# Expert runs of 32 tokens on four 32-column tiles in place of 64 tokens on two, in a decoder step with a 32-expert MoE

## The chip, the cores and the metric

The kernel runs on one core of one Trainium2 chip. The metric is the device time of one execution in microseconds; lower is better. The kernel before has a median of 1510.28 us over three runs (1509.3 to 1513.43).

## The reference

One layer of an autoregressive decoder for 256 prompt tokens and 8 single-token samples (264 tokens, width 1024, float32). First comes a trunk: one combined input projection, attention with forget gates (16 heads; the samples read 1024 cached positions each from pages), a causal convolution branch, a gated merge of the two, and a layer norm. Then a layer of 32 experts, a residual and a second layer norm. The change touches only the expert layer:

```python
logits = x @ w_router + b_router
top_logits, top_idx = lax.top_k(logits, 4)
top_w = jax.nn.softmax(top_logits, axis=-1)
combine = einsum('tk,tke->te', top_w, one_hot(top_idx, 32))
out = zeros_like(x)
for e in range(32):
    gu = x @ w_gate_up[e] + b_gate_up[e]                 # 1024 -> 2048
    gate = minimum(gu[:, :1024], 7.0)
    up = clip(gu[:, 1024:], -7.0, 7.0)
    act = (up + 1.0) * gate * sigmoid(1.702 * gate)
    out += combine[:, e:e+1] * (act @ w_down[e] + b_down[e])   # 1024 -> 1024
```

A token has weight zero in all but four experts, so the kernel computes each expert only on the tokens that chose it. On these inputs the router sends to experts 0 to 31 this many tokens (they sum to 264 x 4 = 1056): 56, 7, 12, 53, 10, 42, 46, 7, 25, 52, 58, 42, 37, 23, 49, 83, 27, 21, 11, 10, 21, 19, 33, 41, 9, 23, 17, 53, 14, 39, 85, 31.

## The kernel before

**Runs.** The expert layer is a loop over runs. A run is one expert and up to CAP of its tokens; CAP is 64. An expert with more tokens has several runs, one behind the other. The list of runs is made on the chip from the token counts: VectorE raises a flag per expert for each multiple of CAP that its count exceeds, adds the flags and their running sum, and writes for each place in the list the expert, which of its runs it is and the expert's number of order ("visit") into `items`. If expert 0 has further runs they stand at the end of the list, as visit 32, since its first run starts before the list is known.

**Weights.** One expert's weights are 12 chunks of 1 MiB: eight of `w_gate_up` (one for 128 rows of the input, 2048 columns) and four of `w_down` (256 rows of the inner width, 1024 columns). The buffer `ring` has 12 places of 1 MiB, so it holds exactly one expert. SyncE issues the gate/up chunks into places 0 to 7 (`load_gate_up`, whose DMA is line 350), GpSimd the down chunks into places 8 to 11 (`load_down`, line 494). Each waits until the product that read the place last has counted up `weights_used`. The count it waits for is that of the last run of the expert ahead (`first_item`), as all runs of an expert read the same places:

```python
def load_gate_up(e, i):
    for c in range(KT):
        sp.wait_ge(sem["weights_used"], (i - 1) * PLACES + (c + 1))
        load_chunk(gate_up(e, c), c)
```

The first run of all is another case: expert 0's gate/up chunks lie in places 8 to 11 and 0 to 3, and expert 1's last four chunks are loaded into places 4 to 7 before the stage begins. Expert 0's down chunks go into places 8 to 11 as soon as the first four products of expert 0 have read them.

**One run on TensorE.** A product keeps up to 64 tokens as the stationary operand, on one half of the array's columns, and streams 512 columns of weights; two products on the two halves fill two 64-column tiles. For each of eight chunks `gate_up` (line 878) runs four such products. `down` (line 898) runs four for each of four chunks. The loop is a pipeline over runs. `step(i)` runs the gate/up products of run i; between them it turns the weights of the one-hot selection of an earlier run (`turn_columns`, line 868), scatters the output of run i-2 back to the tokens (`scatter`, line 861), gathers the tokens of run i+1 (`gather_tiles`, line 827) and transposes them (`turn_tokens`, line 851). Then follow the down products of run i-1, and between the first and second of their chunks the transposes of run i's gate/up result (`turn_gate_up`, line 886).

**The other engines.** For each run ScalarE copies the gathered rows out of PSUM (line 1055), applies the first layer norm's scale and bias to the transposed tokens in eight pieces (line 1205), copies half of the gate/up result and the down result, and computes the sigmoid. VectorE copies the other half of the gate/up result (line 1647), adds the biases in four pieces (line 1657), forms the activation (line 1670), makes the one-hot selections (lines 1638, 1642) and adds the scattered outputs into the sum (line 1690). The list of runs is made in lines 1695 to 1728. SyncE and GpSimd only issue loads in this stage.

## Time and profile before

| | before |
|---|---|
| runs (us) | 1509.3, 1510.28, 1513.43 |
| profiled execution, its own time (us) | 1513.61 |
| span of the profiled execution (us) | 1512.0 |
| busy share of the span: PE, DVE, ACT, POOL | 94%, 41%, 20%, 13% |
| moved by the gate/up and input queue (q1) | 389.69 MB |
| moved by the down-weight queue (q0) | 134.23 MB |
| read from HBM, over the span | 522.83 MB, 349 GB/s |

PE is TensorE's matmuls, DVE VectorE, ACT ScalarE, POOL GpSimd, SP SyncE. Busy shares are means over the whole span, which has stages with different limits: the first 490 us or so are the trunk, the rest the expert layer. A stage is therefore read from the slices and from stretches of time of its own. PEclk is the granted TensorE clock, as a share of 2.4 GHz. A group of instructions has its count, its busy time, the mean duration of one, and the idle time just ahead of it with what ended that.

### The profile page before, as it was taken

What the parts mean: (1) busy time and instruction counts of PE and PEld (TensorE: products, weight loads), DVE (VectorE), ACT (ScalarE), POOL (GpSimd) and SP (SyncE); (2) the same over time, 40 slices, a digit from 0 to 9 for tenths busy, and PEclk for the clock granted to TensorE, in tenths of its full rate; (3) what the DMA queues carried; (4) which work ended last, traced back from release to release, by engine and by line L of the source; (5) the groups of instructions that cost most, each with busy time, mean ns of one, the idle gap of its engine ahead of it and who ended that gap; (6) DMA issues with size and microseconds to landing.
All of it is one profiled execution on the core that took longest, in us unless ns stands there. A gap on an engine that the chain in (4) does not pass through costs nothing.

```text
span 1512.0 us, 22420 instructions
## 1 busy us (share of the span) xinstructions
PE 1428.7 (94%) x6955; PEld 673.7 (45%) x6956; DVE 623.7 (41%) x1389; ACT 297.5 (20%) x746; POOL 189.2 (13%) x205
## 2 busy tenths in 40 slices
PE   8988899899999999999999999999999999999996
PEld 6766686344774333333333333333333333333333
DVE  0498868998324332232322323233232232323224
ACT  1202012444301312111211211121121121112111
POOL 1345530000000000100100010000010011001000
PEclk9999999999999899999999999999999999999998
DMA  9799986892941899999999999899999999999853
GB/s 273 234 358 373 379 288 268 318 371 96 355 161 49 326 364 418 417 418 417 418 417 417 418 417 418 321 351 418 418 418 418 417 417 417 416 418 417 349 212 140
DMA packets 148146, 526.80 MB, mean 348 GB/s; under 512 B 21317, under 2 KB 62846, under 8 KB 115323
## 3 DMA queue, kind: packets, MB, share of 16 engines
q1 hardware_dynamic: 112302, 389.69, 66.2%
q0 software_dynamic: 34816, 134.23, 22.4%
q10 hardware_dynamic: 989, 2.40, 0.4%
q8 instruction: 19, 0.31, 0.1%
q14 instruction: 20, 0.16, 0.0%
HBM read 522.83 MB, written 4.40 MB: 349 GB/s over the span
## 4 chain that ended last, share of the span: by engine, by line
PE 44%; DMA 40%; DVE 6%; SPq 3%; DVEq 3%; issue 2%; ACT 1%; POOL 0%; POOLq 0%; ACTq 0%
DMA ring<-in_w_down 23%; DMA ring<-in_w_gate_up 15%; PE pb L878 14%; PE pb L541 9%; PE pb L898 8%; PE pb L827 2%; DVEq L1338 2%; PE pb L861 2%; PE pb L634 1%; DVEq L1304 1%; DVE proj L1395 1%; PE pb L733 1%; PE pb L886 1%; DVE proj L1401 1%; SPq L266 1%
## 5 line engine op out<-in xcount | busy, mean ns | idle before, releaser
L878 PE MATMUL pb<-ring,v_nat 128*64 128x512 f32 x2176 | 512.5, 602 | 12.8 <-DMA ring<-in_w_gate_up 11.4
L878 PEld LDWEIGHTS pb<-ring,v_nat 128*64 128x64 f32 x2176 | 144.1, 137 | 279.8 <-issue 257.2
L898 PE MATMUL pb<-ring,proj 128*64 128x512 f32 x1088 | 250.4, 597 | 12.1 <-DMA ring<-in_w_down 11.3
L541 PE MATMUL pb<-xT,ring 128*128 128x264 f32 x1024 | 238.2, 395 | 17.1 <-DMA ring<-in_w_in 16.3
L541 PEld LDWEIGHTS pb<-xT,ring 128*128 128x128 f32 x1024 | 198.0, 194 | 55.9 <-issue 17.0
L494 POOL DMA_DIRECT2D ring<-in_w_down x128 | 91.5, 715 | 1015.6 <-PE pb L898 860.2
L1055 ACT COPY v_nat<-pb 128x512 f32<-128x512 f32 (+1 forms) x108 | 62.9, 585 | 645.2 <-PE pb L827 340.0
L898 PEld LDWEIGHTS pb<-ring,proj 128*64 128x64 f32 x1088 | 73.4, 136 | 158.3 <-issue 129.9
L1690 DVE TENSOR_TENSOR xT<-xT,pb 128x264 f32<-128x264 f32 x256 | 92.5, 423 | 92.8 <-PE pb L861 92.8
L1647 DVE COPY v_nat<-pb 128x512 f32<-128x512 f32 x34 | 23.5, 691 | 194.4 <-PE pb L878 194.4
L457 POOL TENSOR_TENSOR ring<-ring 128x1024 f32<-128x1024 f32 x32 | 87.0, 2725 | 88.6 <-DMA ring<-in_cache_k 41.8
L827 PE MATMUL pb<-proj,v_nat 128*64 128x512 f32 x408 | 94.7, 597 | 0.6 <-DVE v_nat L1585 0.6
L1205 ACT ACTIVATE v_nat<-pb,cpar 128x64 f32<-128x64 f32 x272 | 84.2, 423 | 1.2 <-PE pb L851 1.2
L1657 DVE TENSOR_TENSOR proj<-pb,asc 128x256 f32<-128x256 f32 x136 | 48.1, 416 | 73.7 <-PE pb L886 73.7
L1638 DVE TENSOR_SCALAR lf<-asc 128x128 f32 (+1 forms) x102 | 28.9, 338 | 117.1 <-PE pb L868 117.0
L861 PE MATMUL pb<-lf,v_nat 64*128 64x264 f32 x512 | 74.3, 409 | 0.0
L861 PEld LDWEIGHTS pb<-lf,v_nat 64*128 64x128 f32 x512 | 44.1, 186 | 55.6 <-issue 26.0
L1642 DVE TENSOR_SCALAR v_nat<-asc 128x64 f32 (+3 forms) x102 | 19.4, 246 | 118.8 <-PE pb L827 117.8
L1055 ACT COPY proj<-pb 128x264 f32 (+4 forms) x58 | 22.7, 399 | 191.9 <-PE pb L541 166.2
L1332 DVE TENSOR_REDUCE S_smp<-ring 128x1024 f32 x48 | 58.2, 1212 | 3.2 <-issue 3.2
L1670 DVE TENSOR_TENSOR proj<-proj 128x512 f32<-128x512 f32 x34 | 23.5, 692 | 85.7 <-PE pb L898 85.6
L1395 DVE SCALAR_TENSOR_TENSOR proj<-proj,cw 128x255 f32<-128x255 f32 (+14 forms) x120 | 56.0, 470 | 2.1
(304 smaller groups left out, 996.2 us busy)
## 6 DMA issues: line engine op xcount, KB each, us to landing
ring<-in_w_gate_up SPq DMA_DIRECT2D x256, 1024.0 KB, 16.7
ring<-in_w_down POOLq DMA_DIRECT2D x128, 1024.0 KB, 16.3
ring<-in_cache_k SPq DMA_DIRECT2D x64, 512.0 KB, 6.9
ring<-in_cache_v SPq DMA_DIRECT2D x64, 512.0 KB, 6.1
ring<-in_w_in SPq DMA_DIRECT2D x28, 1024.0 KB, 9.7
ring<-q_scratch SPq DMA_DIRECT2D x8, 512.0 KB, 9.3
ring<-in_w_attn_proj SPq DMA_DIRECT2D x4, 1024.0 KB, 9.3
ring<-in_w_out SPq DMA_DIRECT2D x4, 1024.0 KB, 12.2
```

Of the source, the lines that this page charges most:

```text
L457: nc.gpsimd.tensor_tensor(prodP[j % 2], ring[:, 4 + g // 2, (g % 2) * D:(g % 2 + 1) * D], qb[par], ALU.mult).then_inc(sem["prodP_full"], 1)
L494: pool.dma_start(ring[:, KT + k, :].rearrange("p (t n) -> p t n", t=2), dn_v[bass.ds(e, 1), k, :, :, :].rearrange("o p t n -> (o p) t n"))\
L541: last = mm(pb[m % 2][:, 0:TOK], w[:, k, (m % 2) * P:(m % 2 + 1) * P], src[:, k, :], start=(k == 0), stop=(k == KT - 1))
L827: last = mm(pb[3][half * CAP:(half + 1) * CAP, :], sel[:, t, :], y_rows_1[t][:, half * 512:(half + 1) * 512], start=t == 2, stop=t == 1)
L861: last = mm(pb[b][:, 0:TOK], out_sb[r, q * P:(q + 1) * P], selT[r, :], start=True, stop=True)
L878: last = mm(pb[b][half * CAP:(half + 1) * CAP, :], lhs, ring[:, place, c0:c0 + 512], start=c == 0, stop=c == KT - 1)
L898: last = mm(pb[b][half * CAP:(half + 1) * CAP, :], act_buf[:, 2 * k + t, :], ring[:, place + k, c0:c0 + 512], start=k == 0 and t == 0, sto ...
L1055: return nc.scalar.copy(out, in_)
L1205: last = nc.scalar.activation(xg[:, j, half * CAP:(half + 1) * CAP], bank(4, 4)[:, j, half * CAP:(half + 1) * CAP], ACT.Identity, bias=b_c ...
L1332: return v.tensor_reduce(S_smp[:, g, bass.ds(s * H, H)], prod.rearrange("p (h d) -> p h d", h=H), X, ALU.add)
L1395: stt(acc, proj[:, bass.ds(u0, SEQ - d)], w_d, acc, ALU.mult, ALU.add)
L1690: tt(accT[:, k, :], accT[:, k, :], pb[b][:, 0:TOK], ALU.add)\
```

## The change

CAP becomes 32. The list has 68 places in place of 64 and up to eight flags per expert. Expert 0 always has the first two runs of the list (the second may be empty), and only a third and further ones go to the end. The tokens of a run now lie on 32 columns of the array, and four products on the four 32-column tiles stand where two stood on halves. A gate/up chunk is still four products of 512 columns, now into one PSUM bank; a down chunk is eight products of 256 columns, and so is the gather. Only the last two runs keep 512-column down products, two to a row of weights, into two of the four tiles (`wide`), and their result is copied in two pieces.

```diff
-CAP = 64
+CAP = 32
...
-    LIST = 64
+    LIST = 68
     assert SEQ == 2 * P and D == 1024 and FF == D and PAGE == P and H * HD == D and NS == 8 and NPG == 8
-    assert E + N_EXTRA + 2 < LIST and CAP * 4 <= TOK <= CAP * 5
+    assert E + N_EXTRA + 2 < LIST and CAP * 8 <= TOK <= CAP * 9
...
+            proj[:, m0 + 256 * i:m0 + 256 * (i + 1)].rearrange("p (k s) -> p k s", s=CAP) for i in range(4))
+        gu_buf = proj[:, m0:m0 + 512].rearrange("p (q j s) -> p q j s", j=4, s=CAP)
...
+        selw = lf_cols[:, TOK:TOK + 4 * NT * CAP].rearrange("p (t s) -> p t s", s=4 * CAP)
 
...
+        def quarter(q):
+            return slice(q * CAP, (q + 1) * CAP)
+
+        def scattered(q, half):
+
+            part = 2 * (q % 2) + half
+            return part, q // 2
...
             for c in range(4):
-                sp.wait_ge(sem["weights_used"], 8 + (c + 1))
+                sp.wait_ge(sem["weights_used"], PLACES + 4 + (c + 1))
                 load_chunk(gate_up(1, c), c)
...
             for k in range(4):
-                pool.wait_ge(sem["weights_used"], 4 + (k + 1))
+                pool.wait_ge(sem["weights_used"], PLACES + (k + 1))
...
                 for t in tiles:
-                    for half in range(2):
-                        last = mm(pb[3][half * CAP:(half + 1) * CAP, :], sel[:, t, :],
-                                  y_rows_1[t][:, half * 512:(half + 1) * 512], start=t == 2, stop=t == 1)
+                    for q in range(4):
+                        last = mm(pb[3][quarter(q), 0:256], sel[:, t, :],
+                                  y_rows_1[t][:, q * 256:(q + 1) * 256], start=t == 2, stop=t == 1)
                 return last
...
-                for j in range(4):
+                for j in range(2):
                     last = tr(pb[4][:, j * P:(j + 1) * P], x_rows_g[:, j * P:(j + 1) * P], ident[:, :])
...
                     for half, b in enumerate(SCATTER_BANKS[q % 2]):
-                        r = slice(half * CAP, (half + 1) * CAP)
-                        last = mm(pb[b][:, 0:TOK], out_sb[r, q * P:(q + 1) * P], selT[r, :], start=True, stop=True)
+                        part, c = scattered(q, half)
+                        r = quarter(part)
+                        last = mm(pb[b][:, 0:TOK], out_sb[r, c * P:(c + 1) * P], selT[r, :], start=True, stop=True)
                     last.then_inc(sem["scatter_mm"], 1)
```

The products of one run, on TensorE:

```diff
                 pe.wait_ge(full[place], loaded(place, visit_no))
-                lhs = xg[:, c % 4, c // 4 * CAP:(c // 4 + 1) * CAP]
-                for b in range(2):
-                    for half in range(2):
-                        c0 = half * FF + b * 512
-                        last = mm(pb[b][half * CAP:(half + 1) * CAP, :], lhs, ring[:, place, c0:c0 + 512],
-                                  start=c == 0, stop=c == KT - 1)
+                for q in range(4):
+                    last = mm(pb[0][quarter(q), :], xg[:, c, :], ring[:, place, q * 512:(q + 1) * 512],
+                              start=c == 0, stop=c == KT - 1)
...
 
-                pe.wait_ge(sem["gu_copied"], i * 2)
-                for j in range(KT):
-                    last = tr(bank(5 + j // 4, 4)[:, j % 4, :], gu_sb[:, j * P:(j + 1) * P], ident[:, :])
+                pe.wait_ge(sem["gu_copied"], i)
+                for j in range(4):
+                    last = tr(bank(5, 4)[:, j, :], gu_sb[:, j * P:(j + 1) * P], ident[:, :])
                 last.then_inc(sem["gu_turned"], 1)
...
-            def down(i, loads, chunks, b=2):
+            def down(i, loads, chunks, b=2, wide=False):
 
                 place = KT
                 pe.wait_ge(sem["act_ready"], i)
                 for k in chunks:
                     pe.wait_ge(down_full[k], loads * 16)
                     for t in range(2):
-                        for half in range(2):
-                            c0 = t * D + half * 512
-                            last = mm(pb[b][half * CAP:(half + 1) * CAP, :], act_buf[:, 2 * k + t, :],
-                                      ring[:, place + k, c0:c0 + 512],
+                        parts, n = (2, 512) if wide else (4, 256)
+                        for q in range(parts):
+                            c0 = t * D + q * n
+                            last = mm(pb[b][quarter(2 * q if wide else q), 0:n], act_buf[:, 2 * k + t, :],
+                                      ring[:, place + k, c0:c0 + n],
                                       start=k == 0 and t == 0, stop=k == 3 and t == 1)
                     last.then_inc(sem["weights_used"], 1)
...
-            down(n_items, loads, range(0, 1), 1)
+            down(n_items, loads, range(0, 1), 1, True)
```

The second step of the list, which is now expert 0's second run and takes its weights from the places of the first:

```diff
-                now = 1 if first else visit_of(i)
+                now = 0 if first else visit_of(i)
                 pe.wait_ge(sem["xg_ready"], i * KT + (1 if first else KT))
-                pe.wait_ge(sem["gu_copied"], i * 2)
-                gate_up(now, 0, 0)
+                pe.wait_ge(sem["gu_copied"], i)
+                gate_up(now, 0, (0 + 8) % PLACES if first else 0)
                 if first:
                     turn_gate_up(i)
                     pe.wait_ge(sem["xg_ready"], i * KT + KT)
...
+                gate_up(now, 1, (1 + 8) % PLACES if first else 1)
...
+                gate_up(now, 7, (7 + 8) % PLACES if first else 7)
                 loads = 1 if first else visit_of(i - 1) + 1
-                down(i, loads, range(0, 1))
+                down(i, loads, range(0, 1), wide=last)
                 turn_gate_up(i + 1)
-                down(i, loads, range(1, 4))
+                down(i, loads, range(1, 4), wide=last)
```

ScalarE copies the whole gate/up result in one piece and VectorE no longer copies any of it; VectorE adds all biases in one operation:

```diff
-                copy(x_rows_g, pb[3][:, :]).then_inc(sem["rows_copied"], 1)
+                copy(x_rows_g, pb[3][:, 0:256]).then_inc(sem["rows_copied"], 1)
...
-                    for j in range(4):
-                        k = 4 * half + j
-                        last = nc.scalar.activation(xg[:, j, half * CAP:(half + 1) * CAP],
-                                                    bank(4, 4)[:, j, half * CAP:(half + 1) * CAP], ACT.Identity,
+                for q in range(4):
+                    for j in range(2):
+                        k = 2 * q + j
...
-                copy(out_sb, pb[2][:, :]).then_inc(sem["out_copied"], 1)
+                copy(out_sb[:, 0:256], pb[2][:, 0:256]).then_inc(sem["out_copied"], 1)
+
+            def copy_wide(b):
+
+                for half in range(2):
+                    last = copy(out_sb[quarter(2 * half), :], pb[b][quarter(2 * half), :])
+                last.then_inc(sem["out_copied"], 1)
 
             def copy_gate_up(i, used):
                 act.wait_ge(sem["weights_used"], used)
-                copy(gu_sb[:, 512:1024], pb[1][:, :]).then_inc(sem["gu_copied"], 1)
...
             copy_columns(i - 2)
             copy_gate_up(i, i * PLACES + KT)
             sigmoid(i + 1)
-            copy_out(i, PLACES - 1)
...
-            copy(out_sb, pb[1][:, :]).then_inc(sem["out_copied"], 1)
+            copy_wide(1)
             for t in range(2):
...
             def gate_and_up(i, e):
 
                 dve.wait_ge(sem["gu_turned"], i)
-                for out, part in ((g_buf, 0), (u_buf, 1)):
...
-                            .to_broadcast([P, 4, CAP])
-                        tt(out[:, 4 * a:4 * a + 4, :], turned, bias, ALU.add)
+                bias = bias_gu[:, bass.ds(e * 16, 16)].rearrange("p (q j) -> p q j", j=4).unsqueeze(3)\
+                    .to_broadcast([P, 4, 4, CAP])
+                tt(gu_buf, pb[5][:, :].rearrange("p (j q s) -> p q j s", j=4, q=4), bias, ALU.add)
```

The list of runs, on VectorE:

```diff
+            dve.wait_ge(sem["b_copied"], 1)
+            for c in range(8):
                 ts(flags[:, c, :], counts, float(CAP * (c + 1)), None, ALU.is_gt)
...
-            ts(more[:, E:E + 1], more[:, 0:1], -1.0, None, ALU.add)
-            fence()
-            v.memset(more[:, 0:1], 0.0)
+            ts(more[:, E:E + 1], more[:, 0:1], -1.0, 0.0, ALU.add, ALU.max)
+            fence()
+            ts(more[:, E:E + 1], more[:, E:E + 1], -1.0, None, ALU.add)
+            v.memset(more[:, 0:1], 1.0)
             fence()
...
-            stt(list_cols[:, 1:2], again, kidx, first, ALU.add, ALU.subtract)
+            stt(first, again, 2.0, first, ALU.mult, ALU.subtract)
+            fence()
+            tt(list_cols[:, 1:2], kidx, first, ALU.add)
             v.tensor_copy(list_cols[:, 2:3], visit)
...
-            one_hot(sel, 1, 0, False).then_inc(sem["sel_ready"], 1)
+            one_hot(sel, 0, 1, False).then_inc(sem["sel_ready"], 1)
```

How TensorE's instructions stand now at two places. The second step of the list begins as follows before (line 878 is a gate/up product, line 886 a transpose of the gate/up result; `full0` is the arrival of the chunk in place 0):

```order
L878 MATMUL pb<-ring,v_nat 64x512 [waits full0,gu_copied,xg_ready]
L878 MATMUL pb<-ring,v_nat 64x512 x3
L886 MATMUL pb<-ident,v_nat 128x128 [waits gu_copied]
L886 MATMUL pb<-ident,v_nat 128x128 x7
L878 MATMUL pb<-ring,v_nat 64x512 [waits full1,xg_ready]
L878 MATMUL pb<-ring,v_nat 64x512 x3
```

And the same place in the changed kernel, where line 885 is the gate/up product and line 893 the transpose:

```order
L885 MATMUL pb<-ring,v_nat 32x512 [waits full8,gu_copied,xg_ready]
L885 MATMUL pb<-ring,v_nat 32x512 x3
L893 MATMUL pb<-ident,v_nat 128x128 [waits gu_copied]
L893 MATMUL pb<-ident,v_nat 128x128 x3
L885 MATMUL pb<-ring,v_nat 32x512 [waits full9,xg_ready]
L885 MATMUL pb<-ring,v_nat 32x512 x3
```

The step reads place 8 where it read place 0, and four transposes stand where eight stood.

The end of the loop's step on TensorE before, from the read of the next visit number (line 921) to the last down product (line 898):

```order
L921 ISA
L921 TENSOR_LOAD proj
L921 ISA x2
L894 ISA [waits act_ready]
L898 MATMUL pb<-ring,proj 64x512 [waits down_full0]
L898 MATMUL pb<-ring,proj 64x512 x3
L884 ISA
L886 MATMUL pb<-ident,v_nat 128x128 [waits gu_copied]
L886 MATMUL pb<-ident,v_nat 128x128 x7
L898 MATMUL pb<-ring,proj 64x512 [waits down_full1,act_ready]
L898 MATMUL pb<-ring,proj 64x512 x3
L898 MATMUL pb<-ring,proj 64x512 [waits down_full2]
L898 MATMUL pb<-ring,proj 64x512 x3
L898 MATMUL pb<-ring,proj 64x512 [waits down_full3]
L898 MATMUL pb<-ring,proj 64x512 x3
```

And in the changed kernel (line 906 is the down product, line 893 the transposes):

```order
L929 ISA
L929 TENSOR_LOAD proj
L929 ISA x2
L901 ISA [waits act_ready]
L906 MATMUL pb<-ring,proj 32x256 [waits down_full0]
L906 MATMUL pb<-ring,proj 32x256 x7
L891 REGISTER_ALU
L893 MATMUL pb<-ident,v_nat 128x128 [waits gu_copied]
L893 MATMUL pb<-ident,v_nat 128x128 x3
L906 MATMUL pb<-ring,proj 32x256 [waits down_full1,act_ready]
L906 MATMUL pb<-ring,proj 32x256 x7
L906 MATMUL pb<-ring,proj 32x256 [waits down_full2]
L906 MATMUL pb<-ring,proj 32x256 x7
L906 MATMUL pb<-ring,proj 32x256 [waits down_full3]
L906 MATMUL pb<-ring,proj 32x256 x7
```

Each down chunk has eight products of 32x256 in place of four of 64x512; the order of products, transposes and waits is the same.

## Rows read from the trace of the kernel before

**Rows 1.** The page's 40 slices: what the DMA engines moved in each, in GB/s.
```profile
GB/s 273 234 358 373 379 288 268 318 371 96 355 161 49 326 364 418 417 418 417 418 417 417 418 417 418 321 351 418 418 418 418 417 417 417 416 418 417 349 212 140
```

**Rows 2.** Stretch, length, busy us (count) by engine (PE to POOL), PEclk, DMA share, GB/s.
```profile
490.00:500.00 10.00, 6.97 (x20) 3.52 (x22) 3.73 (x19) 4.11 (x10) 0.00 (x0) 0.52 0.71 298
500.00:560.00 60.00, 59.01 (x278) 22.25 (x276) 21.42 (x69) 12.90 (x32) 5.90 (x8) 0.97 0.90 346
700.00:800.00 100.00, 97.98 (x482) 35.35 (x482) 29.99 (x83) 16.37 (x41) 8.56 (x12) 1.00 1.02 418
950.00:1100.00 150.00, 148.62 (x735) 54.42 (x733) 44.76 (x120) 28.63 (x74) 12.14 (x17) 1.00 0.94 377
1400.00:1490.00 90.00, 87.39 (x434) 32.44 (x432) 25.95 (x69) 12.83 (x31) 5.71 (x8) 1.00 0.70 276
1490.00:1500.00 10.00, 7.98 (x61) 4.15 (x57) 2.66 (x5) 2.54 (x4) 0.00 (x0) 1.00 0.01 4
```

**Rows 3.** Groups of instructions by line, from the page: the two weight products.
```profile
L878 PE MATMUL pb<-ring,v_nat 128*64 128x512 f32 x2176 | 512.5, 602 | 12.8 <-DMA ring<-in_w_gate_up 11.4
...
L898 PE MATMUL pb<-ring,proj 128*64 128x512 f32 x1088 | 250.4, 597 | 12.1 <-DMA ring<-in_w_down 11.3
```

**Rows 4.** Timeline of PE from 953 to 984: start, duration, instructions [idle before].
```profile
954.38 1.89 PE L898 MATMUL pb<-ring,proj 128*64 128x512 f32 x8
...
974.17 2.74 PE L827 MATMUL pb<-proj,v_nat 128*64 128x512 f32 x12
976.74 3.60 PE L878 MATMUL pb<-ring,v_nat 128*64 128x512 f32 x16
...
982.63 1.89 PE L898 MATMUL pb<-ring,proj 128*64 128x512 f32 x8
```

**Rows 5.** Timeline of PE in the attention stage: sixteen products on four 32-column tiles.
```profile
294.06 1.92 PE L634 MATMUL pb<-ring,S_smp 128*32 128x512 f32 x16
```

**Rows 6.** Timeline of all engines at the entry of expert 30.
```profile
1417.97 1.94 PE L878 MATMUL pb<-ring,v_nat 128*64 128x512 f32 x8 [1.39 <-DMA ring<-in_w_gate_up]
...
1419.74 1.89 PE L898 MATMUL pb<-ring,proj 128*64 128x512 f32 x8
...
1419.95 0.58 ACT L1055 COPY v_nat<-pb 128x512 f32<-128x512 f32 x1 [7.33 <-PE pb L878]
...
1420.43 2.48 ACT L1205 ACTIVATE v_nat<-pb,cpar 128x64 f32<-128x64 f32 x8
...
1422.29 0.72 POOL L494 DMA_DIRECT2D ring<-in_w_down  x1 [23.25 <-PE pb L898]
...
1427.78 3.60 PE L878 MATMUL pb<-ring,v_nat 128*64 128x512 f32 x16
...
1429.85 18.82 SPq L350 DMA_DIRECT2D ring<-in_w_gate_up  x8
```

**Rows 7.** Stretches around the same entry, columns as in rows 2.
```profile
1419.00:1420.00 1.00, 1.00 (x8) 0.31 (x6) 0.05 (x1) 0.05 (x1) 0.00 (x0) 1.00 0.35 139
1420.00:1424.00 4.00, 4.00 (x24) 1.71 (x22) 1.83 (x5) 2.91 (x9) 0.72 (x1) 1.00 0.13 16
1424.00:1425.00 1.00, 1.00 (x8) 0.35 (x6) 0.91 (x3) 0.22 (x1) 0.00 (x0) 1.00 0.80 197
```

**Rows 8.** DMA queues (packets, MB, share) in 969-977; then 1430-1433; then 1433-1437.
```profile
q1 hardware_dynamic: 311, 2.29, 67.8%
q0 software_dynamic: 296, 1.12, 34.2%
...
q0 software_dynamic: 249, 0.96, 86.5%
...
q1 hardware_dynamic: 114, 0.93, 55.0%
```

**Rows 9.** Timeline at the start of the expert stage: flags, first down load.
```profile
498.37 0.44 DVE L1696 TENSOR_SCALAR asc<-asc 128x32 f32<-128x32 f32 x4
...
502.30 0.88 POOL L494 DMA_DIRECT2D ring<-in_w_down  x1 [125.69 <-PE pb L878]
```

67 lines of the change are left out of this document (28 added, 39 removed).

## The prediction

> **What bounds the kernel now.** I read the slices of the page first, then stretches of the expert stage, then single steps in the timeline, then the two weight queues. In the slices (40, counted from 0) the engines move 416 to 418 GB/s from slice 15 on but for two dents, at 25 and 26 and from 37 to the end; before 15 lies a third, at the start of the expert stage [rows 1]. One expert is 12 chunks of 1 MiB, so at 418 GB/s a chunk takes 2.51 us and an expert 30.1 us. TensorE is almost as full: 34 runs (2176 records at 64 a run [rows 3]) of 28.25 us, measured from one run's first down product to the next one's where nothing waits (954.38 to 982.63) [rows 4]. So a step is shorter than the load of an expert by 1.9 us, and in the middle of the stage TensorE shows 2 us idle in 100 while the loads run at 418 [rows 2]: the loads set the pace, and a faster TensorE gives nothing there.
>
> The dents are what can be won or lost. The ring holds exactly one expert, and only the last run of an expert frees its places. Against 418 GB/s the stretch 500 to 560 lacks 72 GB/s, or 10.3 us; 950 to 1100 (expert 15, two runs) lacks 41, or 14.7 us; 1400 to 1490 (expert 30, two runs, and the end) lacks 142, or 30.6 us [rows 2]. That is some 56 us of idle transfer. The rest of the stage cannot shrink.
>
> **The runs.** From the token counts of the reference (in the section on it) runs of 64 make 34, which the records confirm, and runs of 32 make 49: two for expert 0 at the start, two for experts 3, 5, 6, 9, 10, 11, 12, 14, 22, 23, 27 and 29, three for 15 and 30, one for the other 17. The repeated experts stand in seven groups: 3; 5, 6; 9 to 12; 14, 15; 22, 23; 27; 29, 30.
>
> **One step after.** Sixteen matmul records of 512 columns take 3.60 us on two 64-column tiles [rows 6] and 1.92 us on the four 32-column tiles of the attention stage [rows 5]: four tiles do run side by side, a wave of about 0.43 us in both. So eight gate/up chunks fall from 13.7 us (0.43 x 4 x 8) to 6.9, four down chunks from 6.9 to 3.4 (half the columns, twice the records, all four tiles), the gather from 2.57 [rows 4] to 1.3. What is left of the 28.25 us, 5.1 us of transposes, scatters and the gaps ahead of them, loses some 1.1 us where transposes halve and gains about that in waits for the additions of VectorE, which now have 0.86 us of matmul between them in place of 1.7. I take 16 us a step, bounds 14 to 18: 12 us to the end of its gate/up part, 4 for its down part. ScalarE's path into the next step, a copy of 0.58 us and eight scaled columns of 2.48 together [rows 6], still fits into the 4 us of the down part, with under 1 us to spare; what is over would come on top of every step. The other edits on VectorE and ScalarE make their work per run smaller, and it lies beside TensorE: VectorE is busy 30 us in 100 before [rows 2], some 8 a step.
>
> The Trainium skill (TensorE: Matmul & The Clock Gate, section on packing small matmuls) gives 2.38 times for three column tiles of 32, less than full gain. The row of the attention stage shows no such loss. By the page's ratio the gate/up part would be some 2 us longer, an estimate, and the sum below some 15 us higher.
>
> **What a repeated expert costs.** Two prices come from the entry of expert 30. A down load: the product that reads the chunk starts at 1419.74 and lasts 1.89 us, GpSimd issues at 1422.29, and the rate is 16 GB/s until 1424 and 197 in the next microsecond [rows 6, 7], so data flow 2.8 us after the read. A gate/up load: the first chunk of the second run is read by about 1429.5, SyncE issues at 1429.85, its queue has no packet before 1433 and 0.93 MB by 1437 [rows 6, 8], so 3.5 us. One more thing: where both queues have work, from 969 to 977, the gate/up queue moves 2.29 MB and the down queue 1.12 [rows 8], about two to one with like packet counts. A down chunk then takes 7.5 us.
>
> Head of a group. While the first run reads the last gate/up chunk nothing of the next expert can be asked for. Data return after one read of 0.9 us, one down read of 0.9 and 2.8 us, 4.6 us. In that time the down queue still delivers its last part, as before, where transfers go on until 1419.7 though the last gate/up chunk is read from 1417.97 [rows 6, 7]. I charge 2 us of idle, bounds 0 and 5.
>
> Follower. Count from R, when the down data of the first expert flow. The second run starts at R+0.5, reads its first chunk by R+1.4, and the next gate/up data flow at R+4.9. Down had the engines alone for 1.95 chunks; the other 2.05 at 7.5 us each land at R+20.4. The run's gate/up part ends at R+12.5, but its last down product has to wait until R+20.4. The next expert's first run then needs 12 us to R+33.3, one down read, and 2.8 us: R+37.0. The load is 30.1 us, so 6.9 us idle; without the late chunk it would be 2. I take 8, because TensorE pauses some 5 us in that wait, and in a stretch with pauses its granted clock was 0.52 (490 to 500) [rows 2]. Bounds 0 and 12.
>
> **The sum.** Start: the first run begins about 1 us sooner (shorter gather, copy, transposes). Before, the first down load is issued at 502.30, after the first run's first chunk [rows 9]; now it waits for the second run of expert 0. Three chunks of 1.7 us at half clock, five of 0.9, about 6 for the list, the second gather, the turned weights and tokens, and a copy and first scaled column of 1.3 put the start of that read at about 514 and data soon after 517. From there the loads hardly pause, while before they run dry again later. By 560, before has moved 346 x 60 = 20.8 MB, 19.8 chunks [rows 2]; 43 us at 2.51 are 17.1. The loss is 2.7 chunks, **+7 us** (4 to 10). Behind the new waits stand only the rest of expert 1's gate/up loads on SyncE and the loop of down loads on GpSimd, which are later anyway. The longer list (four flags at 0.11 us each [rows 9], two more operations with drains) lies beside the first run's first three chunks.
>
> Heads: 7 x 2 = **+14** (0 to 35). Followers 6, 10, 11, 12, 23: 5 x 8 = **+40** (0 to 60). Expert 15: 8 on entry, and inside it, since gate/up of 16 flows only at R+20.9 (two runs and the read) while the down load is done at R+10, 10.9 more; against 14.7 before, **+4**. The end: entry 8 in place of 4.7 (1419.7 to 1424.4 [rows 7]); from the down data of 30 to the last landing before takes 65.6 us (1424.4 to 1490, after which 4 GB/s flow [rows 2]), now 20.9 + 20.1 (eight chunks) + 5.4 (last gate/up read, one down read of 1.7 in halves, 2.8) + 10 = 56.4 if the step keeps up, 59 with its own 12 us; one more copy of 0.6 on the way to the outputs: **-3**. One-run experts: 0, loads hide the step. Together +62. The profiled execution took 1513.6 us around its span of 1512.0, and 1513.6 + 62 is 1575.6; it lies 3.3 us above the median of 1510.3, so on the scale of the medians I forecast **1572 us**, own range 1548 to 1597.
>
> **Rivals.** First, cheap repeats: the last down chunk is in time, since the down queue gets half or more beside gate/up. Heads cost 0, followers 2, expert 15 -2, the end -9, the start 7: +6, 1516 us. For it: at expert 30 the down queue was still busy when TensorE turned to its chunks [rows 6, 7], so its backlog can cover a head. Against it: the two-to-one split, which makes the chunk late in every follower.
>
> Second, the clock. In one-run steps TensorE now works 0.9 us and waits 2.9 (a chunk at two thirds of the rate lands every 3.8). Rows show a granted clock of 0.52, nearly all at 1.2 GHz, where TensorE was busy 7 us of 10 with waits between, and 1.00, 2.4 GHz, where it is full [rows 2]. If the first run of each repeated expert starts at half clock, 6.9 us of gate/up waves become up to 13.8; about 3 us on each of 13 experts reach the load: +39, 1611 us. The Trainium skill (TensorE: Matmul & The Clock Gate, section HAM oscillation) tells of short matmul bursts between DMA waits that stay at half clock; this is the place where it would bite.
>
> Third, faster: both steps fit in one load. If a step is 14 us, two take 28 of the 30.1, followers cost nothing, a run inside expert 15 is so much shorter that it idles 9 in place of 14.7, and the end gains 15; with +5 at the start that is -16, 1494 us. It decides from a step under 14.5 us and a down chunk that is not late. Against it: 5.1 us of a step are transposes and scatters whose count stays, and the late chunk does not depend on TensorE.
>
> That the four tiles do not run side by side would keep a step near 28 us and cost 300 us; [rows 5] exclude it.
>
> **Chances.** Forecast 0.58, cheap repeats 0.17, clock 0.16, faster 0.05, others 0.04. Measurement tells 0.3%, 4.5 us, from no change. Faster 0.06, within 0.03, slower 0.91. The range that leaves out under two in ten runs from 1524 to 1612: it takes in the upper edge of cheap repeats and the clock's price.
>
> **What would show it.** After: 49 runs; gate/up records on 128x32 tiles at 16 in about 1.9 us; a step near 16 us where nothing waits; GpSimd's first weight load near 514; dents at every group, deepest at 9 to 12 and 15; 418 GB/s between; TensorE's last down chunk of the second run waiting for the down queue. The forecast is wrong if the dents at 10, 11 and 12 are under 3 us, or the slices between groups are below 410 GB/s, or the clock row falls under 0.7 while the second run works.

## The result

The changed kernel takes 1580.18 us (median of four runs, 1571.87 to 1583.06) against 1509.79 us for the kernel before in the same comparison: 1.0452 times as long, 95% interval 1.0409 to 1.0496. The forecast was 1572 us in a range of 1524 to 1612, slower with a chance of 0.91. The profiled execution took 1583.06 us around a span of 1581.5; the sum of the prediction gave 1575.6 on that scale.

The page of the changed kernel has TensorE's granted clock and the transfer rate in 40 slices, and the groups of the two weight products:

```profile
PEclk9999999999998979998899999998788897889998
...
GB/s 280 228 356 383 377 292 206 384 316 175 269 54 160 410 387 408 394 328 419 400 315 321 321 420 390 226 423 417 418 417 417 332 351 417 418 379 379 319 284 134
...
L885 PE MATMUL pb<-ring,v_nat 128*32 128x512 f32 x3136 | 440.5, 657 | 74.3 <-DMA ring<-in_w_gate_up 69.8
...
L906 PE MATMUL pb<-ring,proj 128*32 128x256 f32 (+1 forms) x3072 | 229.9, 428 | 113.0 <-DMA ring<-in_w_down 112.4
```

3136 gate/up records are 49 runs of 64 (34 before [rows 3]). The flat 418 of before [rows 1] is broken: a slice is 39.5 us here, and those that hold experts 9 to 12 (slices 20 to 22, counted from 0) carry 315 to 321 GB/s; those with 3 to 6, 15, 22, 27 and 30 also fall. Slices between groups stand at 417 to 423. TensorE is less busy and waits more: 70 us for gate/up chunks and 112 us for down chunks where before it waited 11 for each [rows 3].

Where the 70 us went can be read off the loads. The table compares, in the two traces, when the bytes of all loads up to an expert had moved, so that each row is the time by which that stretch is longer than before (counted from the packets of the two weight queues, back from the end; sums are of unrounded values). A head is the first repeated expert of a group, a follower a repeated expert behind another one, as in the prediction:

| stretch | after, less before (us) | the sum had |
|---|---|---|
| there ahead of the expert stage | -2.9 | 0 |
| experts 0 to 2 | +2.3 | +7 |
| 3, 5, 9, 14, 22, 27, 29, heads of a group | +4.0, 2.3, 1.9, 2.8, 4.7, 3.7, 3.6: +23.0 | +14 |
| 6, 10, 11, 12, 23, followers | +8.5, 9.4, 9.4, 8.9, 10.0: +46.1 | +40 |
| 15 to 17 | +3.0 | +4 |
| 30 to the end | -1.0 | -3 |
| all others | -1.0 | 0 |
| sum | +69.4 | +62 |

The first row is no part of the change's doing as far as the traces show: the same mark lies between 408.4 and 413.0 us in the eleven traces of this case that load as many chunks, and its lowest and highest value both come from kernels with runs of 64.

One follower in full, expert 12 behind expert 11. A step of TensorE holds the gate/up products of its own run and the down products of the run before. The timeline of the changed kernel, engines TensorE, GpSimd (POOL) and SyncE's queue (SPq):

```profile
862.11 1.05 PE L906 MATMUL pb<-ring,proj 128*32 128x256 f32 x16
...
863.84 0.72 POOL L503 DMA_DIRECT2D ring<-in_w_down  x1 [35.71 <-PE pb L906]
...
867.70 11.22 SPq L359 DMA_DIRECT2D ring<-in_w_gate_up  x8
...
878.20 1.05 PE L906 MATMUL pb<-ring,proj 128*32 128x256 f32 x16
...
879.76 1.93 PE L906 MATMUL pb<-ring,proj 128*32 128x256 f32 x32
...
887.02 1.94 PE L906 MATMUL pb<-ring,proj 128*32 128x256 f32 x16 [5.33 <-DMA ring<-in_w_down]
...
888.73 2.45 PE L885 MATMUL pb<-ring,v_nat 128*32 128x512 f32 x16
...
900.14 1.07 PE L885 MATMUL pb<-ring,v_nat 128*32 128x512 f32 x8
...
901.02 1.05 PE L906 MATMUL pb<-ring,proj 128*32 128x256 f32 x16
...
902.76 0.72 POOL L503 DMA_DIRECT2D ring<-in_w_down  x1 [34.89 <-PE pb L906]
```

Expert 11's down loads are asked for at 863.84, the step of its second run begins, and SyncE asks for expert 12's gate/up chunks from 867.70. From the first down product at 862.11 to the next step's at 878.20 a step takes 16.1 us. Then the down products in the second run's step, which are those of the first run, stand still for 5.33 us before the last chunk: it is not there. Only at 888.73 can expert 12's first run start, its last gate/up chunk is read at 900.14, and the next down load leaves at 902.76, 38.9 us after the one before it. The same stretch in short windows (columns as in rows 2):

```profile
884.00:886.00 2.00, 0.00 (x0) 0.00 (x0) 0.00 (x0) 0.00 (x0) 0.00 (x0) 1.00 1.02 424
886.00:888.00 2.00, 0.97 (x12) 0.52 (x16) 0.00 (x0) 0.00 (x0) 0.00 (x0) 0.61 1.03 432
888.00:890.00 2.00, 2.00 (x20) 0.62 (x16) 0.42 (x1) 0.37 (x1) 0.00 (x0) 0.54 1.01 422
...
898.00:900.00 2.00, 2.00 (x22) 0.54 (x14) 0.52 (x3) 0.37 (x1) 0.00 (x0) 1.00 0.00 0
```

In the first window every engine waits while the loads run at 424 GB/s; in the last TensorE is full and nothing is loaded, because every place of the ring is taken. The late chunk moves the wait from TensorE to the loads.

Three stretches from one expert's first down load to the next one's (a single-run expert and the entry of a group; one follower; expert 30 with its three runs):

```profile
755.70:784.80 29.10, 19.97 (x183) 6.50 (x185) 6.30 (x19) 3.46 (x11) 2.85 (x4) 0.87 1.02 416
...
863.84:902.76 38.92, 33.55 (x358) 12.61 (x354) 12.59 (x38) 8.41 (x27) 2.87 (x5) 0.96 0.80 323
...
1496.40:1544.60 48.20, 48.15 (x507) 18.32 (x501) 18.36 (x54) 11.32 (x35) 2.88 (x5) 1.00 0.66 261
```

Idle transfer is the length times (1 - rate / 418): 0.1, 8.8 and 18.1 us. Taken in this way over the 31 such stretches it is 114.6 us, where the kernel before has 50.9. These stretches end when a load is asked for, so the wait until its data flow, which the table counts with the head, falls into the stretch behind; a stretch that ends in a head shows only a part of the head's price.

### The profile page after: what moved, and what is told of

The parts are those of the page before. It is cut to its first block, busy times and chain, and to the rows that moved or that the text cites. A ratio compares the mean times of both kernels' runs of the same rounds, so it can differ in the third digit from the quotient of the medians.

```text
span 1581.5 us, 31561 instructions
## 1 busy us (share of the span) xinstructions
PE 1335.0 (84%) x10838; PEld 638.2 (40%) x10839; DVE 641.3 (41%) x1544; ACT 332.3 (21%) x943; POOL 189.6 (12%) x205
## 3 DMA queue, kind: packets, MB, share of 16 engines
q0 software_dynamic: 34816, 134.23, 21.8%
## 4 chain that ended last, share of the span: by engine, by line
DMA 41%; PE 41%; DVE 6%; issue 3%; DVEq 3%; SPq 3%; ACT 1%; POOL 1%; POOLq 0%; ACTq 0%
DMA ring<-in_w_gate_up 23%; DMA ring<-in_w_down 16%; PE pb L885 13%; PE pb L550 8%; PE pb L906 6%; PE pb L871 2%; PE pb L836 2%; DVEq L1352 2%; DVEq L1318 1%; DVE proj L1409 1%; DVE proj L1415 1%; PE pb L742 1%; PE pb L643 1%; PE pb L893 1%; SPq L275 1%
## 5 line engine op out<-in xcount | busy, mean ns | idle before, releaser
L885 PE MATMUL pb<-ring,v_nat 128*32 128x512 f32 x3136 | 440.5, 657 | 74.3 <-DMA ring<-in_w_gate_up 69.8
L906 PE MATMUL pb<-ring,proj 128*32 128x256 f32 (+1 forms) x3072 | 229.9, 428 | 113.0 <-DMA ring<-in_w_down 112.4
L1063 ACT COPY v_nat<-pb 128x256 f32<-128x256 f32 (+2 forms) x155 | 70.1, 454 | 725.0 <-PE pb L836 310.0
L906 PEld LDWEIGHTS pb<-ring,proj 128*32 128x32 f32 x3072 | 99.9, 119 | 236.6 <-DMA ring<-in_w_down 124.2
L885 PEld LDWEIGHTS pb<-ring,v_nat 128*32 128x32 f32 x3136 | 82.6, 115 | 229.9 <-issue 124.1
L1698 DVE TENSOR_TENSOR xT<-xT,pb 128x264 f32<-128x264 f32 x376 | 136.1, 425 | 38.0 <-PE pb L871 38.0
L1213 ACT ACTIVATE v_nat<-pb,cpar 128x32 f32<-128x32 f32 x392 | 111.4, 398 | 0.8 <-PE pb L860 0.8
L871 PE MATMUL pb<-lf,v_nat 32*128 32x264 f32 x752 | 94.7, 433 | 0.0
L871 PEld LDWEIGHTS pb<-lf,v_nat 32*128 32x128 f32 x752 | 42.0, 182 | 92.5 <-DVE xT L1698 53.1
L836 PE MATMUL pb<-proj,v_nat 128*32 128x256 f32 x1176 | 76.6, 393 | 2.2 <-DVE v_nat L1599 0.7
```

The costliest lines, as they stand in the source:

```text
L836: last = mm(pb[3][quarter(q), 0:256], sel[:, t, :], y_rows_1[t][:, q * 256:(q + 1) * 256], start=t == 2, stop=t == 1)
L871: last = mm(pb[b][:, 0:TOK], out_sb[r, c * P:(c + 1) * P], selT[r, :], start=True, stop=True)
L885: last = mm(pb[0][quarter(q), :], xg[:, c, :], ring[:, place, q * 512:(q + 1) * 512], start=c == 0, stop=c == KT - 1)
L906: last = mm(pb[b][quarter(2 * q if wide else q), 0:n], act_buf[:, 2 * k + t, :], ring[:, place + k, c0:c0 + n], start=k == 0 and t == 0, s ...
L1063: return nc.scalar.copy(out, in_)
L1213: last = nc.scalar.activation(xg[:, k, :], bank(4, 4)[:, j, quarter(q)], ACT.Identity, bias=b_col[:, k:k + 1], scale=g_col[:, k:k + 1])
```

## The experiments

My theory (A in the expectations): one expert fills the ring, only its last run frees places, and the price of a repeated expert has two parts: at its entry the time from the last gate/up landing to the next down data, and in a follower the last down chunk, which is late since the down queue gets a third beside gate/up. The rivals: half clock or the smaller tiles cost something in every step (B); TensorE's two steps, longer than one load, are the price by themselves (C).

### One run per expert

```diff
-                ts(flags[:, c, :], counts, float(CAP * (c + 1)), None, ALU.is_gt)
+                ts(flags[:, c, :], counts, float(1000 * (c + 1)), None, ALU.is_gt)
```

> Each expert gets one run of up to 32 tokens (expert 0 two); the tokens beyond are left out, so part of the expert sum is missing. Theory A (repeated experts alone make the time: the ring holds one expert and only its last run frees places): every dent between the first and the last expert goes. In the changed kernel 114.6 us of transfer are idle between the first and the last expert's first down load at 418 GB/s; 3.0 of them at expert 0 and, with one run, about 4 at the end would stay, so 1580 - 107 = 1473 us, 1465 to 1485, with TensorE idle about half of each step. Theory B (the lower clock in waits or the 32-column step also costs one-run experts): the stretches of one-run experts fall below 410 GB/s and the time is 1490 to 1520.

Measured 1478.44 us. The slices and the stretch from 600 to 1400:

```profile
GB/s 277 220 366 368 371 339 282 241 394 163 275 228 30 167 418 417 417 417 417 418 417 418 417 418 417 418 418 417 418 417 418 417 417 418 417 419 417 418 370 143
```
```profile
600.00:1400.00 800.00, 535.73 (x4725) 173.64 (x4725) 168.45 (x509) 112.31 (x341) 75.63 (x106) 0.82 1.02 418
```

No dent is left from slice 14 to the last expert, though TensorE is busy only 536 of 800 us and its granted clock is 0.82 there. So neither the tiles nor the clock cost anything among experts of one run, and theory B falls for these; what the clock costs at a repeated expert this run cannot show, as it has none but expert 0. The further runs of experts 1 to 31 make 102 us of the changed kernel's time.

### Pieces of 8 KB for the down loads

```diff
-    dn_v = w_down.rearrange("o e (k t p) n -> (o e) k p t n", p=P, t=2)
+    dn_v = w_down.rearrange("o e (k p t) n -> (o e) k p t n", p=P, t=2)
...
-                    last = tr(bank(5, 4)[:, j, :], gu_sb[:, j * P:(j + 1) * P], ident[:, :])
+                    cols = gu_sb[:, j // 2 * 2 * P:(j // 2 + 1) * 2 * P].rearrange("s (p t) -> s t p", t=2)
+                    last = tr(bank(5, 4)[:, j, :], cols[:, j % 2, :], ident[:, :])
```

> The rows of a down chunk are dealt to partitions two by two, so a partition's piece is 8 KB in one go in place of two of 4 KB; the columns of the gate/up result and its biases are turned to match. Theory A (late last down chunk): the down queue gets half beside gate/up in place of a third, a down chunk takes 5 us beside gate/up, the last lands 15 us after the first data in place of 20 to 22, the 5.3 us wait of TensorE ahead of the last down product of a second run goes, and the idle of the experts entered from a two-run expert (6, 10, 11, 12, 15, 23, 30) falls from 8.5-10.5 to about 5: 1580 - 7 x 4 = 1552 us, 1543 to 1562. Theory C (the idle is TensorE's own 32 us for two runs, and the full ring): the idle stays at 8 or more, 1575 to 1585. Theory B (clock): the pause goes and with it the half clock after it, at most 1 us each beyond C, 1570.

Measured 1582.72 us: no gain, and by the total alone theory A would have fallen. The trace says otherwise. The two weight queues (packets, MB, share) beside each other, in the changed kernel from 873 to 883, and here from 876 to 882:

```profile
q1 hardware_dynamic: 372, 2.75, 65.6%
q0 software_dynamic: 371, 1.45, 35.8%
```
```profile
q0 software_dynamic: 174, 1.29, 51.1%
q1 hardware_dynamic: 173, 1.29, 50.7%
```

Both share by packets, one for one; with pieces of the same size the bytes are even. And the same follower has its chunk in time, with no wait before the last down product (timeline of TensorE):

```profile
883.36 2.88 PE L910 MATMUL pb<-ring,proj 128*32 128x256 f32 x48
886.70 1.92 PE L888 MATMUL pb<-ring,v_nat 128*32 128x512 f32 x16 [0.47 <-issue]
```

Two stretches between first down loads, the entry into expert 9 and the follower 12:

```profile
765.80:795.60 29.80, 20.57 (x178) 7.01 (x177) 6.30 (x19) 4.30 (x14) 2.11 (x4) 0.77 0.82 343
867.20:902.70 35.50, 32.79 (x359) 12.32 (x362) 12.59 (x38) 8.56 (x27) 2.13 (x5) 1.00 0.87 354
```

The follower idles 5.4 us in place of 8.8, as theory A has it. But the entry, which cost 0.1 in the stretch above, costs 5.3. Over the seven stretches that end in a follower (6, 10, 11, 12, 15, 23, 30) the idle falls from 65.8 to 40.6 us; over the seven that end in a head it rises from 7.5 to 34. A slow down queue is late for a second run, and just for that still has work when a head leaves the gate/up queue with none: at the entry of 9 the last down chunk of 8 lands 4.2 us behind the last gate/up chunk of 9 in the changed kernel, and here 1.6 us ahead of it. The expectation had the first half and not the second.

### Pieces of 2 KB for the down loads

```diff
-                pool.dma_start(ring[:, KT + k, :].rearrange("p (t n) -> p t n", t=2),
-                               dn_v[bass.ds(e, 1), k, :, :, :].rearrange("o p t n -> (o p) t n"))\
+                for c0 in (0, 512):
+                    pool.dma_start(ring[:, KT + k, :].rearrange("p (t n) -> p t n", t=2)[:, :, c0:c0 + 512],
+                                   dn_v[bass.ds(e, 1), k, :, :, c0:c0 + 512].rearrange("o p t n -> (o p) t n"))\
```

> Each down chunk is issued as two transfers of half the columns, so its pieces are 2 KB in place of 4 KB; nothing else. Theory A: beside gate/up the down queue gets a fifth (one of four bytes of the other), the last chunk lands only when the gate/up loads are through, about 29 us after the first data in place of 21; the wait ahead of the last down product grows by 8 to 9 us in each of seven followers: 1580 + 60 = 1640 us, 1615 to 1660. Theory C: down chunks are not on the path, 1578 to 1590 (GpSimd issues eight transfers in place of four).

Measured 1606.05 us (1596.24 to 1611.47), under the expectation's range. The edit did not do what it was meant to. The queue's line of the page:

```profile
q0 software_dynamic: 36864, 134.23, 22.6%
```

32768 of these packets carry 4096 bytes, as many as in the changed kernel (whose queue has 34816 in all), and the others 4 bytes, so two pieces of 2 KB travel in one packet; from 882 to 892 the queue again has 381 packets beside 382. The share stayed a third. What the longer time comes from no run isolates; in the trace the follower's down loads start more slowly (with the down queue alone, 1.44 MB from 872 to 877 against 1.95 from 866 to 871 at the same place of the changed kernel), which twice the transfers to issue would do. It neither supports nor contradicts the late chunk.

### The first two down products earlier

```diff
                 gate_up(now, 5, (5 + 8) % PLACES if first else 5)
+                down(i, loads, range(0, 1), wide=last)
                 gate_up(now, 6, (6 + 8) % PLACES if first else 6)
                 if not last:
                     turn_tokens(i + 1)
+                down(i, loads, range(1, 2), wide=last)
                 gate_up(now, 7, (7 + 8) % PLACES if first else 7)
-                down(i, loads, range(0, 1), wide=last)
+                down(i, loads, range(2, 3), wide=last)
                 turn_gate_up(i + 1)
-                down(i, loads, range(1, 4), wide=last)
+                down(i, loads, range(3, 4), wide=last)
```

> TensorE's order in a step: the first two of the four down chunks of the run before are read between gate/up chunks 5, 6 and 7 in place of behind 7; waits on the count of reads follow. Theory A (a head's idle is the time from the last gate/up landing over two reads and the issue to the first down data): the down loads are asked for about 5 us sooner, while gate/up loads still flow; the heads' idle of 3.4 to 4.1 us goes at all seven groups (they cost 23 us in all), and followers fall from 9 to about 3: 1580 - 20 - 40 = 1520 us, 1505 to 1540. Theory C (TensorE's 32 us for two runs, its waits for the copies that lost their cover): each step of a repeated expert gets 1 us longer and the idle stays, 1575 to 1600.

The waits that count reads follow the new order. Measured 1530.93 us, 49 less than the changed kernel. GpSimd now asks for a down load while the step's gate/up chunks are still being read (timeline around expert 11):

```profile
839.55 1.05 PE L909 MATMUL pb<-ring,proj 128*32 128x256 f32 x16
...
841.29 0.72 POOL L506 DMA_DIRECT2D ring<-in_w_down  x1 [27.01 <-PE pb L909]
...
842.65 1.04 PE L888 MATMUL pb<-ring,v_nat 128*32 128x512 f32 x8
```

The entry into expert 9 and the follower 12, as above:

```profile
740.00:770.70 30.70, 21.64 (x177) 6.37 (x177) 6.30 (x19) 4.19 (x13) 2.85 (x5) 0.78 1.02 417
841.30:874.60 33.30, 32.26 (x358) 12.34 (x354) 12.60 (x38) 8.17 (x26) 2.90 (x5) 1.00 0.96 377
```

The stretches that end in a head idle 0.3 us over seven in place of 7.5. Counted as in the first table, the heads cost 4.1 us in place of 23.0 and the five followers 18.4 in place of 46.1, so both parts of theory A are nearly gone. The stretch of follower 12 is 33.3 us with TensorE busy 32.3 of them: two steps of 16.6. So theory C is what is left there, 3.2 us more than a load.

Two more runs on this kernel. In the first each gate/up product waits only for its own eighth of the scaled tokens:

```diff
-                pe.wait_ge(sem["xg_ready"], i * KT + (1 if first else KT))
+                pe.wait_ge(sem["xg_ready"], i * KT + 1)
...
+                if xg_count is not None:
+                    pe.wait_ge(sem["xg_ready"], xg_count)
```

> The early-down kernel, and each gate/up product waits only for its own eighth of the scaled tokens in place of all eight before the first. Theory A (followers now cost TensorE's two steps of 16.6 us against a load of 30.1, 33.25 us each): the 0.5 us gap ahead of each step's first product goes, two steps take 32.2 us, and seven followers and the three-run experts give back 1 us each or a little more: 1531 - 10 = 1521 us, 1517 to 1526. Rival (followers are held by the loads' latency, not by TensorE): 1529 to 1532.

Measured 1532.82 us (1527.99 to 1535.49), no change. The expectation misread the gap ahead of a step's first product, which the trace puts down to ScalarE. Most of it is still there with that wait gone:

```profile
849.66 1.92 PE L890 MATMUL pb<-ring,v_nat 128*32 128x512 f32 x16 [0.38 <-ACT v_nat L1220]
```

It was 0.50 us with the whole wait; 0.12 us a step belonged to the scaled tokens and the rest is likely the loop's own turn, which no run isolates. The follower's stretch fell from 33.3 to 33.0 us, which is what two steps shorter by 0.12 would do if TensorE sets it, and too little to tell it apart in the time. The total is the rival's, so that TensorE sets a follower's pace rests here on its busy time and not on this run.

The second adds the 8 KB pieces (both diffs above together):

> The early-down kernel (runs of 32) with the 8 KB pieces of the 8 KB kernel, so that the down queue gets half beside gate/up. Theory A (with the early order the followers' 33.25 us are TensorE's two steps, and the heads are covered by down loads that are asked for early): no wait on a down chunk is left that a larger share could shorten, and the cover no longer needs a slow down queue: 1531 us, 1526 to 1536. Rival (the early order works because the last down chunk is in time, and a larger share gives still more): 1510 to 1522. Rival (the heads lose their cover again, as the 8 KB kernel alone showed): 1550 to 1560.

Measured 1536.31 us (1532.18 to 1540.11), just above theory A's range, far from the rivals, and 5 us more than the early order alone. With the early order a larger share of the down queue hardly helps the followers (12 still takes 33.3 us, and all five cost 16.6 in place of 18.4). It does take back a part of the heads' cover: counted as in the first table they cost 12.9 us where the early order alone has 4.1.

### Expert 0's second run at the end, as before

```diff
-                sp.wait_ge(sem["weights_used"], PLACES + 4 + (c + 1))
+                sp.wait_ge(sem["weights_used"], 8 + (c + 1))
...
-                pool.wait_ge(sem["weights_used"], PLACES + (k + 1))
+                pool.wait_ge(sem["weights_used"], 4 + (k + 1))
...
-                now = 0 if first else visit_of(i)
+                now = 1 if first else visit_of(i)
```

(and the list's lines as in the kernel before.)

> The changed kernel with expert 0 as before: its first run first, its second at the end of the list with its 12 chunks loaded again, so the first down load again waits for the first run's reads alone. Theory A: the second load is 30.1 us that nothing hides, as the idle stretches of repeated experts have no free place; the start gives back 2 to 7 us: 1580 + 30 - 5 = 1605 us, 1600 to 1613. Rival (the extra load fits into the idle transfer of some 100 us): 1580 to 1590. Rival (the start as changed costs the 7 us of the prediction or more): under 1603.

Measured 1597.72 us, 17.5 more than the changed kernel. GpSimd's first weight load, here and in the changed kernel, and the latter's first gate/up product:

```profile
495.37 0.88 POOL L503 DMA_DIRECT2D ring<-in_w_down  x1 [122.36 <-PE pb L885]
```
```profile
491.69 5.35 PE L885 MATMUL pb<-ring,v_nat 128*32 128x512 f32 x24 [0.33 <-ACT v_nat L1213]
...
506.62 0.88 POOL L503 DMA_DIRECT2D ring<-in_w_down  x1 [133.28 <-PE pb L885]
```

The first run's first product stands at 493.09 with the old start and at 491.69 in the changed kernel, so the new start delays the first down load by 12.7 us counted from it. The old start pays for a second load of expert 0, 12 chunks or 30.1 us at 418 GB/s, of which some 13 us are given back, as much as the delay. I had priced the delay too low (2 to 7 us) in this expectation; the time came out under theory A's range, where the second rival had put it.

### The early order on the kernel before, and short runs on four tiles

The same order on the kernel before, with runs of 64:

> The kernel before (runs of 64 on two tiles) with TensorE's order of the early-down kernel: first two down chunks between gate/up chunks 5, 6 and 7. Theory A (idle at the entry of a repeated expert and behind its last run is the time from the last gate/up landing to the first down data): of before's 50.9 us of idle transfer 9 us lie at the two entries (6.0 at 15, 3.1 at 30) and go, of the 33 us behind them 4 to 8 go; its steps of 28.25 us have 1.9 us to spare for what loses its cover: 1510 - 15 = 1495 us, 1488 to 1502. Theory C (the moved products uncover the copies and every step of 28.25 us gets longer than a load): 1510 to 1530.

Measured 1510.04 us, ratio 1.0001 (0.9989 to 1.0014): nothing. The stretch from expert 15's first down load to the next expert's in that trace:

```profile
949.70:1004.80 55.10, 55.10 (x274) 20.03 (x274) 17.13 (x46) 10.05 (x26) 2.91 (x5) 1.00 0.87 328
```

And in the kernel before:

```profile
958.40:1013.40 55.00, 55.00 (x272) 19.94 (x269) 16.18 (x44) 9.61 (x25) 2.84 (x4) 1.00 0.90 351
```

TensorE is busy for all of both, and they are equally long; the loads idle 11.9 us now and 8.8 before. The stretch in front gained 3.8 us (2.2 idle in place of 6.0), and 3 of them are lost here. At 15 and 30 the kernel before is bound by two runs of 28.25 us, not by when loads are asked for: theory C, for that kernel.

That named the next edit. In the kernel before, a run with at most 32 tokens (from the third of the list on) now takes the four 32-column tiles, and the others keep the two of 64. Its tokens stand twice in the 64 slots, so only TensorE's two weight products differ:

```diff
+                lhs = xg[:, c % 4, c // 4 * CAP:c // 4 * CAP + (CAP // 2 if narrow else CAP)]
...
+                        r0 = half * CAP + (b * CAP // 2 if narrow else 0)
+                        last = mm(pb[b][r0:r0 + lhs.shape[1], :], lhs, ring[:, place, c0:c0 + 512],
...
+                            if narrow:
+                                r0, s0 = half * CAP + t * CAP // 2, m // 4 * CAP // 2
+                                last = mm(pb[b][r0:r0 + CAP // 2, :], act_buf[:, m, s0:s0 + CAP // 2],
+                                          ring[:, place + k, c0:c0 + 512], start=k == 0, stop=k == 3)
...
+                with pe.If(is_narrow(i)):
+                    with pe.If(is_narrow(i - 1)):
+                        step(i, last=last, narrow=True, before_narrow=True)
```

> The kernel before, with one difference: from the third run of the list on, a run with at most 32 tokens has its gate/up and down products on four 32-column tiles (the list of runs stays that of 64; its tokens stand twice in the 64 slots, so that the rest of the step is unchanged). TensorE branches once per step on two flags of the list. Theory A (around a repeated expert the loads idle as long as TensorE's runs are longer than one load; here the second runs of experts 15 and 30 have 19 and 21 tokens): 12 chunks of 0.86 us less, so 10.3 us less at 15 and as much at 30, and 3 of the last products of 31: 1510 - 23 = 1487 us, 1482 to 1495. Rival (the branches cost every step more than the 1.9 us it has to spare): 1512 to 1550. Rival (the idle is latency of the loads, not TensorE): 1505 to 1512.

Measured 1499.53 us, 0.9935 times before (0.9916 to 0.9955), less than half the expected gain. The stretches ahead of expert 15 and of expert 15:

```profile
930.90:964.70 33.80, 29.83 (x149) 10.31 (x148) 9.62 (x26) 6.47 (x18) 2.85 (x4) 0.90 0.62 255
964.70:1006.60 41.90, 41.54 (x272) 13.88 (x269) 16.24 (x44) 8.79 (x22) 2.87 (x4) 1.00 0.98 391
```

Expert 15 itself idles 2.7 us in place of 8.8; but the stretch that ends in its entry idles 13.2 in place of 6.0, so nothing is won at 15. Its first run, still of 64, starts late: a gap of 2.70 us and first products at half clock (the row in the last section) stand ahead of it, and then it takes its full length before it reaches the down products. What the kernel gained lies at expert 30, where entry and expert idle 16.3 us together in place of 27.2.

With the early order on top:

> The mixed kernel with the order of the early-down kernel. Theory A: with the second runs short, TensorE no longer fills the time at 15 and 30, so the 3 us that the early order won at each entry and lost again behind it now stay: 1481 us, 1474 to 1488. Rival (the early order is worth nothing on runs of 64): the same as the mixed kernel within 3 us.

Measured 1489.63 us, 0.9872 times before (0.9852 to 0.9891). The same two stretches:

```profile
921.80:954.60 32.80, 28.45 (x151) 9.71 (x147) 8.74 (x23) 5.03 (x13) 2.82 (x4) 1.00 1.02 416
954.60:999.80 45.20, 43.80 (x276) 14.16 (x274) 17.11 (x46) 10.05 (x26) 2.86 (x4) 1.00 0.94 377
```

The entry of 15 is free, expert 15 idles 4.4 us, and the order that was worth nothing on runs of 64 is worth 10 us once TensorE is no longer the bound. This kernel is faster than both.

## Why the prediction held, and where its terms were off

**The step.** 16 us were taken, 16.1 stand in the trace. Sixteen matmul records on four tiles take 1.92 us (the row at 849.66 above, as in [rows 5]), against 3.60 on two [rows 6]: 1.88 times, nearly all of the factor of two. The prediction had weighed a sentence of the Trainium skill (TensorE: Matmul & The Clock Gate, section on packing small matmuls) by which three tiles of 32 give 2.38 times; the estimate worked out from it (2 us more a step) did not come about.

**The follower.** Its clock was laid out from R, the first down data, at about 865.4 here. The end of the second run's gate/up part was put at R+12.5 and stood at R+13; the late down chunk at R+20.4, and the wait ended at R+21.6; the next down data at R+37, and the next load was issued at R+37.4, with data 1.4 us behind. The 8 KB kernel shows that it is the share that makes the chunk late: with even shares the wait is gone and 3.4 us of 8.8 with it. The charge of 8 us was 1.2 low (46.1 over five followers): the next run's gate/up part ends 2.5 us later than worked out, 1.2 of it by the later chunk, 0.8 by the last down read and 0.5 by the start of the next run, both of which ran in part at half clock (a granted clock of 0.61 and 0.54 in the two windows above; the last down read took 1.94 us in place of 1.05, the next sixteen records 2.45 in place of 1.92). Of the 8 us charged, 1 stood for the clock, which took 1.3.

The Trainium skill (DMA: Bandwidth & Descriptors, section on queues, rings and completion order) has each engine go round the queues packet by packet. This case's trace agrees: 372 packets beside 371, and 173 beside 174 when the pieces are of one size.

**The heads.** Mis-sized: 2 us each were charged, 3.3 measured (23.0 over seven). The step that failed is "Data return after one read of 0.9 us, one down read of 0.9". The cover held: at the seven heads the last down chunk of the expert ahead lands 2.9 to 6.5 us behind the last gate/up chunk of the head, where 2.6 had been taken. But at five of them (5, 14, 22, 27, 29) both reads ran at half clock for all or most of their time. The entries of 9 and 22 in the changed kernel (the last gate/up chunk, the first down chunk, the load that is asked for):

```profile
782.16 1.07 PE L885 MATMUL pb<-ring,v_nat 128*32 128x512 f32 x8 [2.33 <-DMA ring<-in_w_gate_up]
783.05 1.07 PE L906 MATMUL pb<-ring,proj 128*32 128x256 f32 x16
784.80 0.72 POOL L503 DMA_DIRECT2D ring<-in_w_down  x1 [16.42 <-PE pb L906]
```
```profile
1225.11 1.93 PE L885 MATMUL pb<-ring,v_nat 128*32 128x512 f32 x8 [1.39 <-DMA ring<-in_w_gate_up]
1226.82 1.51 PE L906 MATMUL pb<-ring,proj 128*32 128x256 f32 x16
1229.03 0.72 POOL L503 DMA_DIRECT2D ring<-in_w_down  x1 [23.81 <-PE pb L906]
```

The granted clock is 1.00 from 781 to 784 and 0.50, 1.2 GHz, from 1225 to 1227. From the start of the last gate/up read to the ask it is 2.6 us at 9 and 3.9 at 22; at the other four it is 4.3. At all five the transfers stop before the new data come, so this wait reaches the loads: 8 us over five heads, of the 9 by which the term was too low. In both rows TensorE had waited for the chunk, and why the clock fell at one and not at the other no run isolates. The early-order kernel, which asks ahead of the last gate/up read, shows that this wait is nearly the whole price of a head (4.1 us over seven are left); the 8 KB kernel shows what it costs without the cover, 47 us over seven.

**The start.** Mis-sized: +7 charged, +2.3 measured within the stage. The read that releases the first down load was put at 514 and began at 505.21, and the load left at 506.62. The first run began 6.6 us sooner than before where the sum had 1 (491.69 above, and in the kernel before):

```profile
498.31 8.22 PE L878 MATMUL pb<-ring,v_nat 128*64 128x512 f32 x24 [0.33 <-ACT v_nat L1205]
```

4.6 us of that are no part of the change: the router's products ahead of the stage, the same in both kernels, already start at 473.84 and 478.41. And from the first run's first product to that read it took 13.5 us where the sum had 16.9, as the five later chunks ran at full clock with hardly a wait.

**Expert 15 and the end.** +3.0 and -1.0, +4 and -3 charged. The three runs of 30 keep TensorE busy for 48.15 of 48.20 us, so the end is set by its steps, and the gain from shorter ones outweighed the extra run by 1 us where the sum had 3.

**The rivals.** Cheap repeats fell by the wait of 5.33 us. The second rival, the clock, came true in part. In single-run experts the clock fell and cost no transfer, as the kernel with one run per expert shows with 418 GB/s at a mean clock of 0.82. But it cost 1.3 to 1.7 us at each of five heads, and 1.3 behind the late chunk of the follower above, where it was at half for 3.4 us; the rival had priced 3 us on each of 13 experts (the list has 14 such). I had written that a clock row under 0.7 while the second run works would speak against the forecast: the 0.54 and 0.61 stand behind the wait, at the end of the second run's step and the start of the next one, and while the second run works, from 868 to 882, it is 1.00.

**What offset what.** The terms summed to 62 where 69.4 stand. Heads were 9 and followers 6 too low, the end 2; the start was 5 too high, 15 and the rest 2; and the changed kernel's trace was 2.9 us ahead when the experts began, which the sum had no term for. That the total is nearer than its parts is luck: terms that were too low and too high offset each other.

## What to carry to other kernels

Where a buffer holds exactly one unit of work and only its last reader frees it, splitting the work into more readers per unit costs a gap per unit, as the follower shows; faster readers pay only where the readers set the pace (at expert 30 of the mixed kernel, not in single-run experts). Ask in which order the buffer's parts are freed and bring forward the read that frees what the next load needs first: that gave 49 us here. And where a fix gives nothing alone, see from the trace what gave the gain back before dropping it: the early order gave nothing on runs of 64 (1.0001) and 10 us once a part of them was short.
